# Expert scatter on four row tiles, and layer borders taken by token tile, in a two-layer trunk

## What was changed

The scatter of an expert uses row tiles: group j of 32 rows of `ys` and `GT` holds the four column quarters of the result, so four products with 32 rows each, 128 output rows and 256 columns go to four banks, summed over three groups of tokens. `Gg` and `GT` hold each group four times. One copy of 128 x 768 replaces the twelve copies of 32 x 256 into `ys`. The scatter comes after all gate and up products of the first chunk, not between them, and VectorE forms the first products ahead of the adds. At the end `out` is stored in four pieces. The norms work in halves of a token tile, tile 0 through to `hT` before tile 1 is added; the first input projection, the first dense chunk and the router take token tile 0 before tile 1. The last three down products of the dense layer are reordered by token tile, and its banks are others.

```diff
@@ scatter
-            def scatter(ve, qs, banks=(7, 3, 7, 3)):
-                for q in qs:
-                    if q == 0:
-                        pe.wait_ge(ys_ready.sem, 2 * ve + 2)
-                        pe.wait_ge(gt_ready.sem, ve + 1)
-                    if banks[q] in banks[:q]:
-                        pe.wait_ge(x_added.sem, 4 * ve + q - 1)
-                    mm(ps[:, banks[q], :], GT[0:CAP, q // 2, :], ys[0:CAP, (q % 2) * 512:(q % 2) * 512 + 512],
-                       start=True, stop=True).then_inc(sc_full.sem, 1)
+        def scatter_place(j, tt, last):
+            return (4 * tt + j, 0) if last else (4 + j, 256 * tt)
+            def scatter(ve, last=False):
+                pe.wait_ge(ys_ready.sem, ve + 1)
+                pe.wait_ge(gt_ready.sem, ve + 1)
+                for tt in range(TT):
+                    for g in range(3):
+                        for j in range(4):
+                            rows = slice(GROUP * j, GROUP * j + GROUP)
+                            b, at = scatter_place(j, tt, last)
+                            ins = mm(ps[:, b, at:at + 256], GT[rows, tt, g, :], ys[rows, g, :],
+                                     start=(g == 0), stop=(g == 2))
+                            if g == 2 and (j % 2 if last else tt):
+                                ins.then_inc(sc_full.sem, 1)
@@ expert, TensorE
-                    gate_up(v, 0, (0, 1))
-                    scatter(ve, (0, 1))
-                    gate_up(v, 0, (2,))
-                    scatter(ve, (2, 3))
-                    gate_up(v, 0, (3,))
+                    gate_up(v, 0, range(GUQ))
+                    scatter(ve)
...
                     for tt in range(TT):
-                        ins = pe.transpose(ps[0:CAP, 6, tt * P:(tt + 1) * P], Gg[:, tt, :], ident[:])
+                        for g in range(3):
+                            four = Gg[:, tt, g].rearrange("p j s -> p (j s)")
+                            ins = pe.transpose(ps[:, 5 + tt, g * P:(g + 1) * P], four, ident[:])
@@ expert, ScalarE
-                        for j in range(4):
-                            steps_done(act, v, ("d", D_UNITS - 1), (j,))
-                            for g in range(3):
-                                ins = act.copy(ys[GROUP * g:GROUP * g + GROUP, 256 * j:256 * j + 256],
-                                               ps[GROUP * j:GROUP * j + GROUP, 4 + g, 0:256])
-                            if j % 2:
-                                ins.then_inc(ys_ready.sem, 1)
+                        steps_done(act, v, ("d", D_UNITS - 1))
+                        act.copy(ys, ps[:, 4:7, 0:256]).then_inc(ys_ready.sem, 1)
@@ expert, VectorE
-                    add_pieces(ve, range(4))
                     products(v, 0)
+                    add_pieces(ve)
                     dve.wait_ge(gt_full.sem, e)
-                    dve.tensor_copy(GT[0:CAP], v3(ps[0:CAP, 6, 0:2 * P], 2)).then_inc(gt_ready.sem, 1)
+                    dve.tensor_copy(GT, ps[:, 5:7, 0:3 * P].rearrange("p a (g t) -> p a g t", g=3)).then_inc(gt_ready.sem, 1)
@@ store
-            for tt in range(TT):
-                sp.wait_ge(x_added.sem, 4 * NE + 2 * tt + 2)
-                sp.dma_start(out[tt * P:(tt + 1) * P, :], x[:, tt, :]).then_inc(out_sem, 16)
+            for i in range(4):
+                tt, at = i // 2, 512 * (i % 2)
+                sp.wait_ge(x_added.sem, 4 * NE + i + 1)
+                sp.dma_start(out[tt * P:(tt + 1) * P, at:at + 512], x[:, tt, at:at + 512]).then_inc(out_sem, 16)
@@ norm, VectorE
+                for tt in range(TT):
+                    qs = (2 * tt, 2 * tt + 1)
+                    if add:
+                        for q in qs:
+                            add(q)
+                    need(dve, sumsq, layer, 4 * (n - 1) + 2 * tt + 2)
+                    do(stt(ssx[:, tt:tt + 1], ssh[:, 2 * tt:2 * tt + 1], D * EPS, ssh[:, 2 * tt + 1:2 * tt + 2],
+                           ALU.add, ALU.add), rs_in)
                     need(dve, rs_out, layer, 2 * (n - 1) + tt + 1)
-                    do(ts(xh[:, tt, :], x[:, tt, :], rsx[:, tt:tt + 1], None, ALU.mult), xh_ready)
...
+                    for q in qs:
+                        c = slice(512 * (q % 2), 512 * (q % 2) + 512)
+                        do(ts(xh[:, tt, c], x[:, tt, c], rsx[:, tt:tt + 1], None, ALU.mult), xh_ready)
+                    for q in qs:
+                        t = has(dve, layer, ("h" if n == 1 else "h2", q))
+                        k = 4 * (q % 2)
+                        do(tt_op(hT[:, k:k + 4, tt * P:(tt + 1) * P], v3(t, 4),
+                                 bc(g[:, k:k + 4], [P, 4, P], 2), ALU.mult), h_evac)
@@ first input projection, TensorE
-                norm_transpose(layer, "h", 1)
-                fm(layer, 4)
+                norm_transpose(layer, "h", 1, 0)
+                first_fm(layer, FM_ORDER[0])
...
+            def first_fm(layer, q):
+                t = acquire(pe, layer, ("fm", q))
+                for tt in range(TT):
+                    need(pe, h_evac, layer, 2 * tt + 2)
+                    for i in range(2):
+                        w = unit(pe, layer, ("fm", 2 * q + i))
+                        for k in range(KT):
+                            ins = mm(t[:, i * T + tt * P:i * T + (tt + 1) * P], w[:, k * P:(k + 1) * P],
+                                     hT[:, k, tt * P:(tt + 1) * P], start=(k == 0), stop=(k == KT - 1))
+                        if tt == 0 and i == 0:
+                            norm_transpose(layer, "h", 1, 1)
+                filled(ins, ("fm", q))
@@ dense, TensorE
+                def first_gate_up():
+                    for b in range(TT):
+                        need(pe, h_evac, 0, 4 + 2 * b + 2)
+                        for q in range(GUQ):
+                            w = v3(dense_slot(("g", 0, q))[:, 0:D], GUK)
+                            for kk_ in range(GUK):
+                                k = q * GUK + kk_
+                                ins = mm(ps[:, DENSE_GU[b], :], hT[:, k, b * P:(b + 1) * P], w[:, kk_, :],
+                                         start=(k == 0), stop=(k == KT - 1))
...
+                            if b == 0 and q == GUQ // 2 - 1:
+                                norm_transpose(0, "h2", 2, 1)
+                        ins.then_inc((gu_done if b == TT - 1 else gu_done0).sem, 1)
...
-                for c in range(NC_):
+                first_gate_up()
+                for c in range(1, NC_):
                     gate_up(c, range(0, GUQ // 2))
-                    if c:
-                        turn(c - 1)
+                    turn(c - 1)
                     gate_up(c, range(GUQ // 2, GUQ))
-                    if c:
-                        down(c - 1)
+                    if c < NC_ - 2:
+                        down(c - 1, range(TT))
+
+                down(NC_ - 3, (0,))
+                down(NC_ - 2, (0,))
                 turn(NC_ - 1)
-                down(NC_ - 1)
+                down(NC_ - 3, (1,))
+                down(NC_ - 1, (0,))
+                down(NC_ - 2, (1,))
+                down(NC_ - 1, (1,))
@@ router, TensorE
                 for tt in range(TT):
+                    if tt:
+                        norm_transpose(1, "h2", 2, 1)
                     need(pe, h_evac, 1, 6 + 2 * tt)
```

More of the change, by code:

```diff
@@ L264, in trunk @@
         av = v3(take(512), 2)
-        avT = take(512).rearrange("p (b f s) -> p b f s", b=2, f=2)
+        avT = take(3 * 512).rearrange("p (n b f s) -> p n b f s", n=3, b=2, f=2)
         xgT = v3(take(KT * CAP), KT)
-        ys = take(1024)
+        ys = v3(take(3 * 256), 3)
         G = v3(take(TT * CAP), TT)
-        Gg = v3(take(TT * CAP), TT)
-        GT = v3(take(256), TT)
+        Gg = take(TT * 3 * P).rearrange("p (a g j s) -> p a g j s", a=TT, g=3, j=4)
+        GT = take(TT * 3 * P).rearrange("p (a g t) -> p a g t", a=TT, g=3)
         rt = take(1024)
@@ L287, in trunk @@
         ssx, rsx, ssy, ssa, dec = (small_tile(2) for _ in range(5))
-        ncm, ael = small_tile(4), small_tile(4)
+        ncm, ael, ssh = small_tile(4), small_tile(4), small_tile(4)
         dtr, dta, dte, dtl, dtu, sa, gst, amx = (small_tile(8) for _ in range(8))
@@ L318, in trunk @@
         pole_d = flag("pole_d", 2)
-        sumsq = flag("sumsq", 4)
+        sumsq = flag("sumsq", 8)
         rs_in = flag("rs_in", 4)
         rs_out = flag("rs_out", 4)
-        xh_ready = flag("xh_ready", 4)
+        xh_ready = flag("xh_ready", 8)
         h_evac = flag("h_evac", 8)
@@ L420, in trunk @@
         turned = flag("turned", 6)
-        ys_ready = flag("ys_ready", 2)
+        ys_ready = flag("ys_ready", 1)
         router_s = flag("router_s", 2)
@@ L500, in trunk @@
         TILE_ORDER = (
-            [("h", q) for q in range(4)] + [("fm", 4), ("fm", 0), ("fm", 1), ("bu", 0), ("bu", 1), ("fm", 2)]
+            [("h", 0), ("h", 1), ("fm", 4), ("h", 2), ("h", 3), ("fm", 0), ("fm", 1), ("bu", 0), ("bu", 1), ("fm", 2)]
```

(108 more changed lines are left out.)

4 lines of the change are left out of this document (2 added, 2 removed).

## The program it belongs to

```python
for layer in range(DEPTH):
    h = rms_norm(x, ln_mix[layer])
    proj = h @ w_in[layer]
    ...
    x = x + mixed @ w_out[layer]
    h = rms_norm(x, ln_ffn[layer])
    if layer % 2 == 0:
        x = x + swiglu(h, ffn_w_gate[idx], ffn_w_up[idx], ffn_w_down[idx])
    else:
        x = x + moe_swiglu(h, moe_router_w[idx], moe_router_b[idx],
                           moe_w_gate[idx], moe_w_up[idx], moe_w_down[idx])

def swiglu(h, w_gate, w_up, w_down):
    return (jax.nn.silu(h @ w_gate) * (h @ w_up)) @ w_down
```

## Baseline

| what | value |
|---|---|
| median of three runs | 1518.17 us (1517.82 to 1523.66) |
| the profiled execution: its time, its span | 1524.42 us, 1522.3 us |
| TensorE busy, share of the span | 1427.2 us, 94% |
| VectorE, ScalarE busy | 435.8 us, 213.3 us |
| granted clock, mean | 0.979 |
| 740 to 1508 us (experts): TensorE busy, DMA share, clock | 766.94 of 768 us, 0.93, 1.00 |
| 243 to 268 us (dense start): TensorE busy, clock | 19.91 of 25 us, 0.86 |
| 474 to 500 us (dense end): TensorE busy, clock | 21.05 of 26 us, 0.80 |
| 706 to 740 us (router): TensorE busy, clock | 27.10 of 34 us, 0.70 |
| 1508 to 1522 us (the end): TensorE busy, clock | 5.90 of 14 us, 0.69 |
| output projection of layer 0 ends, first dense product starts | 243.05 us, 249.68 us |

### One profiled run, no edit

How to read it: one execution, slowest core, us unless ns; L and a number is a source line. 1 busy time by engine, 2 the same in 40 slices (tenths; PEclk the granted TensorE clock), 3 DMA queues, 4 the chain that set the end, 5 groups by cost and what they waited for, 6 DMA issues and landing times.

```text
span 1522.3 us, 27880 instructions
## 1 busy us (share of the span) xinstructions
PE 1427.2 (94%) x12138; PEld 779.5 (51%) x12138; DVE 435.8 (29%) x842; ACT 213.3 (14%) x482; POOL 160.0 (11%) x232
## 2 busy tenths in 40 slices
PE   7977798999998997879899999999999999999997
PEld 6757663444444875766435344353453534535354
DVE  7988853000002388683200100101001010010100
ACT  2312221000001041321010101001010010100101
POOL 3451253000000215220000000000000000000000
PEclk9989999999999999999799999999999999999998
DMA  7302013444443331002399899999999989999894
GB/s 265 139 29 79 6 56 122 144 148 152 151 152 125 112 112 56 29 29 83 137 357 375 331 389 348 359 372 338 392 348 346 378 334 387 357 344 388 331 390 184
DMA packets 95438, 349.11 MB, mean 229 GB/s; under 512 B 10832, under 2 KB 10832, under 8 KB 95312
## 3 DMA queue, kind: packets, MB, share of 16 engines
q1 hardware_dynamic: 95312, 347.29, 61.3%
HBM read 346.20 MB, written 1.05 MB: 228 GB/s over the span
## 4 chain that ended last, share of the span: by engine, by line
PE 79%; DVE 17%; issue 2%; ACT 1%; POOL 1%; DMA 0%; ACTq 0%; DVEq 0%; POOLq 0%
PE ps L1120 30%; PE ps L1158 15%; PE ps L1009 10%; PE ps L1036 5%; PE ps L734 3%; PE ps L1081 2%; PE ps L1091 2%; PE ps L979 2%; DVE arena L1983 1%; DVE arena L1965 1%; PE ps L1135 1%; DVE arena L1966 1%; DVE arena L1862 1%; PE ps L989 1%; DVE arena L1756 1%
## 5 line engine op out<-in xcount | busy, mean ns | idle before, releaser
L1120 PE MATMUL ps<-ring,arena 128*32 128x512 f32 (+1 forms) x4608 | 465.1, 558 | 1.4 <-DVE arena L2181 0.7
L1120 PEld LDWEIGHTS ps<-ring,arena 128*32 128x32 f32 x4608 | 149.1, 110 | 303.5 <-issue 286.3
L1158 PE MATMUL ps<-ring,arena 128*32 128x256 f32 x4224 | 232.6, 379 | 0.0
L1158 PEld LDWEIGHTS ps<-ring,arena 128*32 128x32 f32 x4224 | 139.3, 110 | 89.0 <-issue 4.7
L1009 PE MATMUL ps<-ring,arena 128*128 128x512 f32 x352 | 156.7, 599 | 2.4 <-DVE arena L2022 1.4
L734 PE MATMUL ps<-arena,ring 128*128 128x256 f32 x576 | 132.8, 392 | 1.8 <-DVE arena L1739 1.8
L734 PEld LDWEIGHTS ps<-arena,ring 128*128 128x128 f32 x576 | 112.4, 197 | 22.2 <-DVE arena L1739 2.6
L2181 DVE TENSOR_TENSOR arena<-arena,ps 128x256 f32<-128x256 f32 (+1 forms) x72 | 27.8, 398 | 319.1 <-ACT arena L1499 319.1
L1009 PEld LDWEIGHTS ps<-ring,arena 128*128 128x128 f32 x352 | 66.7, 192 | 83.3 <-issue 81.9
L2175 DVE TENSOR_TENSOR x<-x,ps 128x512 f32<-128x512 f32 x36 | 24.8, 688 | 253.5 <-PE ps L1081 253.5
L1036 PE MATMUL ps<-ring,arena 128*128 128x512 f32 x176 | 77.4, 593 | 0.7 <-ACT arena L1476 0.7
(11 more groups left out here) (362 smaller groups left out, 1183.3 us busy)
## 6 DMA issues: line engine op xcount, KB each, us to landing
ring<-in_gu_moe SPq DMA_DIRECT2D x352, 512.0 KB, 6.2
ring<-in_d_moe SPq DMA_DIRECT2D x176, 512.0 KB, 7.1
ring<-in_mix_w SPq DMA_DIRECT2D x60, 516.0 KB, 4.2
ring<-in_gu_dense SPq DMA_DIRECT2D x44, 512.0 KB, 3.3
ring<-in_d_dense SPq DMA_DIRECT2D x22, 512.0 KB, 3.3
sw<-in_small_w SPq DMA_DIRECT2D x2, 928.0 KB, 10.2
x<-in_x SPq DMA_DIRECT2D x2, 512.0 KB, 4.3
out_x<-x SPq DMA_DIRECT2D x2, 512.0 KB, 3.5
```

The costliest lines, as they stand in the source:

```text
L1120: ins = mm(o, xgT[:, k, cols(g)], m, start=(k == 0), stop=(k == KT - 1))
L1158: ins = mm(ps[cols(j), 4 + g, 0:256], stationary(q, u, g), w[:, 256 * j:256 * j + 256], start=(u == 0), stop=(u == D_UNITS - 1))
```

## A guess before measuring

The prediction took TensorE to set the time nearly everywhere past the mixers. Its terms, 5 + 6 + 3 + 1.5 + 0.5 + 6 = 22 us, gave 1496 us, taken as 1497, range 1491 to 1506.

## On the chip

Run time went down by 0.75%.

The changed kernel took 1508.43 us (median of four runs, 1506.41 to 1509.92) against 1518.73 us before (four runs). The ratio is 0.9925, with a 95% interval of 0.99 to 0.9949: about 10 us less, half of the 22 us that were forecast, and outside the range. So kernels of different comparisons are set side by side by their ratio to before, not by their times.

What follows compares the result with a forecast made beforehand.

Steps and rivals of the forecast that it cites:

- The experts: Expert stage: scatter on four overlapping row tiles saves 1.0 us, transposes cost 0.45; 0.6 us left, eight times, 5 us.
- the case without overlap: Scatters: four row tiles don't overlap, 10.3 us instead of 3.83, 58 us more, near 1560 us; chance of slower 0.04.
- The end: After the last down product: one copy, 2.8 us of products, adds and stores in four pieces save about 6 us.
- The dense start: Projection end to second dense chunk: tile 0 starts 4.5 us earlier, the 3.1 us shrinks to about 1; saves 6 us.
- The dense end: Last down product to layer 1's first input projection: 0.7 us goes, 7.5 shrinks by 5, 3 given back; saves 3 us.
- The start of layer 0: Start of layer 0: a saving of 0.5 us, stated without a working.
- The router of layer 1: Router: a saving of 1.5 us, stated without a working.

Runs made afterwards that it cites:

- the borders alone: The changed kernel with the scatter part put back to that of the kernel before: 1520.33 us against 1522.45, ratio 0.9986.

## Review

### Why the prediction was half right and the time outside its range

The main cause of the measured gain is the scatter and the end. With only these in the kernel before it took 1509.75 us, 0.9921 of before, and the whole change is at 0.9925. What failed is the worth of the layer borders. The forecast had 11 us for the reordering by token tile; alone it gave 0.9986 (0.9973 to 0.9999), about 2 us. Within it the start of layer 0 and the router failed as steps, and one wait at the dense start was misread.

The forecast was a sum of six terms, one for each stage that the change touches.

- **The experts, forecast 5 us.** Held: 5.5 us in the traces. A scatter of 48 short instructions on four row tiles takes 2.80 us where four long products took 3.83 in two pairs. That the tiles overlap was read from a mixer in which twelve of them took 1.07 us on three tiles, four on each. The forecast did not say how this becomes 2.8 us for twelve on each; three times 1.07 would be 3.2. An estimate that fits both is 0.215 us per instruction of a tile, its own figure for the case without overlap, and 0.21 us once per group: 1.07 and 2.79 us. Four more transposes take back 0.45 us per expert, and an expert turn went from 96.13 to 95.42 us, eight times. The Trainium skill, "TensorEngine Tiling (Array Packing)", section "Key Properties", says that different tiles can load weights and multiply in parallel; the trace agrees, with 58 ns per instruction on four row tiles.
- **The end, forecast 6 us.** Nearly held: 5.4 to 5.6 us. After the last expert, one copy of 0.80 us stands in place of twelve that made TensorE wait 4.57 us, and the scatter behind it takes 2.87 us instead of 5.40 to 7.02 in three traces with the old end. The granted clock in this scatter is 1.00 now and was 0.52 to 0.69 in those three. How much of it the clock gives and how much the row tiles was not separated.
- **The dense start, forecast 6 us.** Nearly held in size, 4.8 to 4.9 us, but in part by another route. Token tile 0 was to start 4.5 us earlier after the projection, and started 3.9 us earlier (2.7 us behind it instead of 6.6). The two scaling instructions of tile 0 took 2.06 us together there, and 0.49 us each at the border of layer 1, where no table is being built on GpSimd at the same time. Another 2 us was to come from a gap of 3.1 us ahead of the second chunk, which would shrink as the halves alternate. That gap was misread: it ran from the end of a part of the first chunk's products, and TensorE stood idle for 1.42 us, before and after alike. What came instead is the clock: the 32 instructions of the first chunk took 16.0 us at a granted clock of 0.87 before and 14.2 us at 1.00 after, less 1 us for the transposes now among them.
- **The dense end, forecast 3 us.** Mis-sized the other way: 5.4 us at the border, less 0.6 us inside the dense layer. With a down product deferred, TensorE now waits 1.35 us ahead of the last gate and up chunk for VectorE's product with `silu`. Of the 5.4 us some 2.4 are the clock again, which the forecast did not count: the first input products of layer 1 took 23.9 us at 0.87 before and some 21.5 us at 1.00 after. That the shorter stops of TensorE bring the clock is argued from three traces with the old borders and five with the new, which agree; no run changed the stops alone.
- **The start of layer 0, forecast as a gain of 0.5 us.** This step failed. It stood in the sum without a working, though VectorE carries most of the chain that ended last in the mixer that follows (some 153 of 226 us). VectorE handles token tile 1 only after the copies of tile 0, and then waits 2.96 us for transposes that TensorE has behind a 3.79 us piece of projection. Its chain of rotation tables starts 4.7 us later, and the output projection of layer 0 ends at 247.0 us instead of 242.6 to 243.0. With both tiles put ahead of the projection in this one place the kernel took 1503.74 us, and 1504.69 us in a second comparison (0.9876 and 0.9891 of before, where the changed kernel has 0.9925). The tables started 4.2 us earlier in all three traces of such kernels, and the projection ended 1.0 to 3.9 us earlier, so the cause is shown and its size is not.
- **The router of layer 1, forecast 1.5 us.** This step failed, and it too had no working: no gain shows. From the end of the output projection to the first expert product it is 25.4 to 27.0 us in the five traces of kernels whose norms work in halves, and 21.3, 23.3 and 25.6 us in the three with the norm of before. The router's sixteen instructions for token tile 1 took 3.58 us, at a granted clock of 0.50, where the sixteen for tile 0 took 1.95. With the order by token tile undone here, on top of the start of layer 0, the time was 1504.78 us against 1504.69, its 32 instructions took 7.00 us, and the clock was again 0.50.
- **The trace read for it.** The profiled execution of before was 5.9 us longer than a second trace of the same kernel, 4.2 us of it in the router stretch. There the router's 32 instructions took 6.83 us in the one and 3.74 us in the other. Nothing in the first trace alone tells that this place swings.

Put together by the second trace of before: +4.4 first mixer, -4.9 dense start, +0.6 dense, -5.5 dense end, +1.6 mixer of layer 1, +5.1 router stretch, -5.5 experts, -5.6 end, which is -9.7 us of span; the medians say -10.3. Of these the +1.6 is a swing that the kernel before itself shows between its two traces, and 4.2 of the +5.1 lie within such a swing. What stays open is whether the changed kernel meets the low clock at the router more often than the kernel before. The granted clock of 695 to 740 us was 0.77 in all five traces with norms in halves (the changed kernel, the borders alone, and three with the start of layer 0 put back), while of three traces with the old borders one had 0.77 and the others 0.85 and 0.89; three are too few to tell. Undoing the token order at the router did not change it, but that kernel's norm still worked in halves, and TensorE stood for 2.94 us there, where the kernel before stands for 1.64 and 1.01 us.

### What to carry to other kernels

Splitting a norm by token tile cost time here where VectorE has the long chain behind the border, and, by the traces, gained where TensorE has it: look at which engine has that chain before another engine's work is put between its steps. A group of small products with few rows is worth spreading over row tiles once a trace has one example of the form that overlaps. Read a gap from the timeline of the engine itself, and not from the chain that ended last, which can leave the engine's last products out. Take a second trace of the kernel before, and do not price a stretch from one trace where its clock differs between executions.

### What the runs showed of the hardware

- On four row tiles, weights of 128 columns hold the rate back little: 48 loads and 48 products of 256 columns went through in 2.80 us, 58 ns each, against 54 ns for the column tiles of the expert products, with weights of 32 columns (192 in 10.36 us).
- The granted clock was low behind a TensorE stop of 4.57 us: the eight instructions of the last scatter took 5.40, 5.90 and 7.02 us in three traces, at 0.69, 0.63 and 0.52, and four of them take 1.91 us inside the expert stage. Behind a stop of 1.09 us it stayed at 1.00. The Trainium skill, "TensorE: Matmul & The Clock Gate", section "What's actually happening", has the throttled clock as the default and activity as what releases it; the three traces with the long stop agree.
- The length of a stop alone does not settle the clock. In the changed kernel TensorE stood for 1.14 and 1.63 us at the end of the dense layer, and the clock stayed at 1.00. It stood for 1.14 and 1.73 us at the router, with sixteen instructions of 8 columns between the two, and the clock was 0.50 behind the second.
- The same scaling instruction of 128 x 512 took 0.49 us alone and up to 1.28 us while GpSimd was running the products of the rotation tables. No run took GpSimd's work away, so this is a coincidence in time and not shown as a cause.
